# Attention scores of a two-layer trunk: one matmul a head in row halves in place of one matmul over a zero-padded K

### What does this kernel compute?

```python
def sliding_window_attention(q, k, v, sinks):
    ...
    scores = jnp.einsum('bnqhgd,bnkhd->bnhgqk', qb, k_band).astype(jnp.float32) * (HEAD_DIM ** -0.5)
    ...
    scores = jnp.where(mask, scores, -jnp.inf)
    sink = sinks.astype(jnp.float32).reshape(N_KV_HEADS, Q_PER_KV)[None, None, :, :, None, None]
    m = jnp.maximum(jnp.max(scores, axis=-1, keepdims=True), sink)
    p = jnp.exp(scores - m)
    denom = jnp.sum(p, axis=-1, keepdims=True) + jnp.exp(sink - m)
    out = jnp.einsum('bnhgqk,bnkhd->bnqhgd', (p / denom).astype(v.dtype), v_band)
```

### What does the change do?

K is kept once, both key heads on their own 64 partitions. A unit's scores are two matmuls, each of which contracts over the 64 partitions of one head and writes a bank of its own (head h writes bank 4 + h, in every unit), where before unit n wrote both heads side by side into bank 4 + n % 2. The scores of a unit now wait for the maxima of the unit before it, not of the one before that. K's rotation ends in one add over 128 partitions instead of two over 64. The zeroing of K on GpSimd is gone.

```diff
-    KP = at("KP", [P, KV_HEADS, NI[0]], F32)
+    KP = at("KP", [P, NI[0]], F32)
...
-                if n >= 2:
-                    pe.wait_ge(nm_ready, n - 1)
+                if n:
+                    pe.wait_ge(nm_ready, n)
                 kw = sum(rows)
-                dst = PS[0:q, S_BANK + n % 2, 0:2 * kw].rearrange("p (h k) -> p h k", h=2)
-                mm(dst, QF[:, t, qb * P:qb * P + q], KP[:, :, qb * P:qb * P + kw], start=True, stop=True).then_inc(s_ready, 1)
+                for h in range(KV_HEADS):
+                    r = slice(h * HD, (h + 1) * HD)
+                    ins = mm(PS[0:q, S_BANK + h, 0:kw], QF[r, t, qb * P:qb * P + q],
+                             KP[r, qb * P:qb * P + kw], start=True, stop=True)
+                ins.then_inc(s_ready, 1)
...
-                    if l == 0:
-                        dve.wait_ge(kp_zero, 2)
-                    for h in range(KV_HEADS):
-                        r = slice(h * HD, (h + 1) * HD)
-                        ins = v.tensor_tensor(KP[r, h, 0:ni], T3[r, 0:ni], rot[r, :], ALU.add)
-                    ins.then_inc(k_rope, 1)
+                    v.tensor_tensor(KP[:, 0:ni], T3[:, 0:ni], rot, ALU.add).then_inc(k_rope, 1)
...
-                        out=SM[0:q, n % 2, h, 0:kw], in0=PS[0:q, S_BANK + n % 2, h * kw:(h + 1) * kw],
+                        out=SM[0:q, n % 2, h, 0:kw], in0=PS[0:q, S_BANK + h, 0:kw],
...
-            g_.memset(KP[HD:P, 0, :], 0.0).then_inc(kp_zero, 1)
-            pool.wait_ge(kp_zero, 1)
-            g_.memset(KP[0:HD, 1, :], 0.0).then_inc(kp_zero, 1)
-            pool.wait_ge(kp_zero, 2)
```

More of the change, by code:

```diff
@@ L435, in trunk_kernel @@
         ones_set, angle_ready, sine_ready = (sem(n) for n in ("ones_set", "angle_ready", "sine_ready"))
-        tables_ready, kp_zero, fin_ready, out_stored = (sem(n) for n in ("tables_ready", "kp_zero", "fin_ready", "out_stored"))
+        tables_ready, fin_ready, out_stored = (sem(n) for n in ("tables_ready", "fin_ready", "out_stored"))
         dve_chain, pool_chain = sem("dve_chain"), sem("pool_chain")
```

### What does the profiler show before the change?

One profiled execution on the slowest core, in us unless ns is written; L12 is line 12 of the kernel. 1 busy time (PEld: TensorE's weight loads), 2 busy tenths in 40 slices (PEclk: granted clock), 3 DMA queues, 4 the chain that ended last, 5 costly groups with the idle time before them and its releaser, 6 DMA issues.

```text
span 694.1 us, 14617 instructions; the slowest of 8 cores (689.0 to 694.1 us)
## 1 busy us (share of the span) xinstructions
PE 578.7 (83%) x6220; PEld 548.0 (79%) x6220; DVE 416.7 (60%) x891; ACT 235.9 (34%) x484; POOL 77.0 (11%) x65
## 2 busy tenths in 40 slices
PE   0229999289999999939999999987979777598796
PEld 0129999278889999939999999987977667588695
DVE  0998766978665646587888888877235401232112
ACT  1256123023332200237666764366142310122211
POOL 3940305502100000000000000001051000000000
PEclk9759999689999999969999999998999989889999
DMA  7998999997468999944666679999699999979991
GB/s 242 318 338 298 339 319 340 334 327 257 178 245 284 313 311 342 342 164 169 213 227 242 221 225 302 339 329 277 233 287 328 340 360 322 339 247 326 341 342 72
DMA packets 36097, 197.39 MB, mean 284 GB/s; under 512 B 5056, under 2 KB 5440, under 8 KB 19520
## 3 DMA queue, kind: packets, MB, share of 16 engines
q1 hardware_dynamic: 36032, 196.45, 84.2%
HBM read 196.18 MB, written 0.26 MB: 283 GB/s over the span
## 4 chain that ended last, share of the span: by engine, by line
PE 68%; DMA 16%; issue 6%; DVE 5%; SPq 4%; ACT 1%; ACTq 0%; DVEq 0%
PE PS L648 28%; PE PS L628 15%; DMA ADA<-ada 14%; PE PS L629 7%; PE PS L666 6%; PE PS L574 3%; SPq L504 2%; DMA WS<-weights 2%; DVE ADA L971 2%; PE PS L601 1%; PE PS L745 1%; PE PS L585 1%; PE PS L732 1%; PE PS L734 1%; PE PS L733 1%
## 5 line engine op out<-in xcount | busy, mean ns | idle before, releaser
L648 PE MATMUL PS<-HF,WS 128*64 128x66 f32 (+1 forms) x2240 | 155.5, 257 | 18.4 <-issue 14.8
L648 PEld LDWEIGHTS PS<-HF,WS 128*64 128x64 f32 (+1 forms) x2240 | 146.6, 158 | 30.2 <-issue 28.3
L971 DVE CUSTOM_DVE_ANT_0 ADA<-ADA,COND 128x1024 f32<-128x1024 f32 x80 | 107.0, 1363 | 25.8 <-DMA ADA<-ada 25.6
L790 ACT ACTIVATE WH<-WS 128x2048 fp32r<-128x2048 f32 (+1 forms) x44 | 82.2, 1873 | 87.4 <-DMA WS<-weights 86.7
L628 PE MATMUL PS<-H,WH 128*128 128x392 f32 x352 | 105.1, 370 | 4.2 <-DVE H L1033 4.2
L961 DVE TENSOR_TENSOR WL<-WS,WH 128x2048 fp32r<-128x2048 f32 (+1 forms) x44 | 98.1, 2234 | 0.1
L629 PE MATMUL PS<-H,WL 128*128 128x196 f32 x352 | 90.1, 256 | 0.0
L628 PEld LDWEIGHTS PS<-H,WH 128*128 128x128 f32 x352 | 67.7, 192 | 4.6 <-issue 4.6
L629 PEld LDWEIGHTS PS<-H,WL 128*128 128x128 f32 x352 | 68.9, 196 | 0.0
L1301 POOL TENSOR_TENSOR MWM<-MIXW,CST 128x256 f32<-128x256 f32 (+4 forms) x24 | 17.7, 763 | 380.2 <-DMA MIXW<-mixw 319.4
L888 ACT ACTIVATE SM<-SM,NMX 128x257 f32<-128x257 f32 (+2 forms) x48 | 22.5, 469 | 109.4 <-DVE NMX L1226 109.4
(11 more groups left out here) (139 smaller groups left out, 890.3 us busy)
## 6 DMA issues: line engine op xcount, KB each, us to landing
WS<-weights SPq DMA_DIRECT2D x126, 1024.0 KB, 10.2
ADA<-ada SPq DMA_DIRECT2D x96, 512.0 KB, 13.9
WS<-weights SPq DMA_DIRECT2D x8, 768.0 KB, 14.8
LN<-ln SPq DMA_DIRECT2D x2, 1024.0 KB, 14.2
X<-x SPq DMA_DIRECT2D x1, 1296.0 KB, 12.4
MIXW<-mixw SPq DMA_DIRECT2D x2, 512.0 KB, 18.7
MIXB<-mixb SPq DMA_DIRECT2D x1, 784.0 KB, 23.1
CST<-consts SPq DMA_DIRECT2D x1, 768.0 KB, 24.6
```

The source lines that it names most:

```text
L648: ins = mm(PS[p0:p0 + width, 2 * u.slot + j, 0:n], WS[w_slot[b]][:, k, c:c + width], src[:, done + k, c0:c0 + n], start=done + k == 0, sto ...
L790: A(WH[:, piece(b), 0:kt], WS[w_slot[b]][:, 0:kt], ACT.Copy).then_inc(w_hi, 1)
L971: v.tensor_tensor_reduce(tile, tile, COND[:], 1.0, 0.0, ALU.mult, ALU.add, accum_out=ADA_SUM[:, n:n + 1]).then_inc(ada_sum, 1)
```

### What were the times without the change?

| | us |
|---|---|
| median of 3 runs | 717.66 |
| lowest and highest | 702.41, 722.83 |
| time of the profiled execution | 695.92 |
| its span on the slowest core | 694.1 |
| TensorE matmul busy | 578.7 (83%) |
| VectorE busy | 416.7 (60%) |
| ScalarE busy | 235.9 (34%) |
| all DMA | 197.39 MB, mean 284 GB/s |
| scores (L574), 48 matmul instructions | 23.5 |

### What was expected?

TensorE was taken to bound layer 0's attention stretch, DMA layer 1's. Saving 6.1 us, less 2.7 for switching and 1.4 for the first wait, gave 2 us under the median: 715.5 us, range 694 to 721 us.

### Faster or slower?

The kernel now needs 0.88% more time.

The change makes the kernel slower by just under one per cent: the ratio to the kernel before is 1.0088, 95% interval 1.0061 to 1.0114. The median after is 708.08 us (703.49 to 710.34, 17 runs), before 716.99 us (699.48 to 756.81, 17 runs). The executions that are compared have means of 701.4 us before and 707.6 us after.

What follows compares the result with a forecast made beforehand.

Steps and rivals of the forecast that it cites:

- In the steady state that costs nothing: Scores waiting for the previous unit's maximum: no cost, as the maximum is out at 186.2 us, the next scores start at 188.86.
- The first pair of units: First projection of layer 0, starting two units at once: the second waits for copy, two maxima and negation, some 1.4 us.
- Halving: Scores in layer 0: with the two heads' halves side by side, a unit's time halves, saving 6.1 us.
- the price of the switch: Switching the array's division, once a unit: 0.17 us each, taking back 16 x 0.17 = 2.7 us in layer 0.
- The gain of 6.1 - 2.7 = 3.4 us: Layer 0 scores: 6.1 us saved by halves side by side, less 2.7 us for switching the array's division.
- What passes through to the end: Layer 0's net 2 us survives the 13.72 us wait for weights, since TensorE, freeing weight buffers, held DMA back before it.
- the net in layer 0: Layer 0 attention: 6.1 us saved, less 2.7 for switching and 1.4 for the first wait, a gain of 2 us.

### Why was the prediction wrong?

Forecast was a gain of 2 us; measured was a loss of 0.88%, about 6 us. The median of 708.08 us lies between the 694 and 721 us that were forecast only because that range was as wide as the scatter of the kernel before.

**The main cause.** With one bank for each head, the next unit's scores (a unit is one pair of heads and one block of queries) can't be written before VectorE has taken the maximum of the unit before. In layer 0 TensorE, which bounds that stretch, idles five times for it, 6.2 us in all. The stretch from the first to the last scores of layer 0, as the mean of the eight cores of each profiled execution (the last two on another chip), beside the mean time:

| kernel | stretch, us | TensorE idle, us | TensorE busy, us | granted clock | time, us |
|---|---|---|---|---|---|
| before | 87.3 | 0.35 | 86.9 | 0.97 | 701.4 |
| after | 93.2 | 6.2 | 87.0 | 0.95 | 707.6 |
| before, with the longer wait alone | 96.1 | 6.5 | 89.6 | 0.94 | 709.5 (before on that chip: 700.2) |
| row halves alone, on two pairs of banks | 85.8 | 0.3 | 85.5 | 0.97 | 700.6 (before on that chip: 700.2) |

The longer wait alone brings the whole loss, and the row halves alone bring none.

**What the wait costs beyond its idle time.** With the wait alone TensorE is busy 2.7 us longer with the same matmuls, and after the change 1.5 us longer than with the row halves alone. The granted clock accounts for both in size, by an estimate from the table: 86.9 x 0.97 / 0.94 = 89.7 us and 85.5 x 0.97 / 0.95 = 87.3 us. Over the first 10 us of the stretch the clock is 0.76 in the mean before and with the row halves alone, 0.63 after the change and 0.62 with the wait alone. Over the 75 us behind these it is 1.00 on every core of the two kernels without the wait; on three of the cores after the change, and on all eight with the wait alone, it falls once more behind one of the waits, to a mean of 0.95 to 0.98. Two of the waits after the change (core 1), one followed by that fall:

```profile
165.08 0.70 PE L575 MATMUL PS<-KP,QF 64*128 64x256 f32 x4 [1.69 <-DVE NMX L1224]
165.72 3.85 PE L651 MATMUL PS<-HF,WS 128*128 128x196 f32 x12
...
178.50 0.70 PE L575 MATMUL PS<-KP,QF 64*128 64x256 f32 x4 [1.25 <-DVE NMX L1224]
179.13 2.26 PE L651 MATMUL PS<-HF,WS 128*128 128x196 f32 x12
```

Behind the wait of 1.69 us the granted clock was 0.63 until 169.35 us, and 12 projection matmuls took 3.85 us; behind the wait of 1.25 us it was 1.00, and the same 12 took 2.26 us. So the change lost 5.9 us to idle time and some 1.5 us to the clock, and the row halves gave 1.5 us back. The prediction had no term for the clock.

**The step that failed: "In the steady state that costs nothing".** It was said of the wait, and rested on one row: the maximum of a projection's unit, out at 186.2 us, long before the next scores at 188.86. But four of layer 0's sixteen units are started at a spatial mix, 16 small matmuls between two projections, with a projection's unit right behind each. A projection issues the transposes after three of its eight steps, a mix only behind all its matmuls, and the maximum waits for those transposes because they free its buffer. The trace of before held the row that shows it, one unit on:

```profile
190.98 0.35 PEld L585 LDWEIGHTS PS<-CST,SM 68*128 68x128 f32 x4
...
191.60 0.17 DVE L1219 COPY SM<-SINK 68x2 f32<-68x2 f32 x1 [2.42 <-PE PS L585]
...
192.02 1.12 PE L574 MATMUL PS<-KP,QF 128*128 128x512 f32 x2
...
192.48 0.17 DVE L1226 TENSOR_SCALAR NMX<-MX 68x2 f32<-68x2 f32 x1
```

These scores start at 192.02 us, while the maximum of the unit before them begins only at 191.60 and its negation starts at 192.48. Under the new wait they must come later. After the change the waits behind the four mixes of layer 0 were 1.69, 1.25, 1.25 and 0.71 us. At the first of them VectorE had also been busy with the rotation of Q until after the transposes. With a third buffer for the masked scores, which frees the maximum from the transposes, all four waits vanished and only that between the first two units was left.

**The first pair of units: right.** Some 1.4 us were forecast for the one place where two units start together; 1.26 us were measured.

**Halving: right in the mechanism, the price of the switch too small.** The two halves run side by side: a second pair issued behind the first added 0.43 us at 256 columns and 0.34 us at 196, half of the 0.86 and 0.66 us of the full matmuls. But two successive late units took 14.18 us before and 14.17 us after, from the first of these rows to the second, before and then after:

```profile
213.49 0.82 PE L574 MATMUL PS<-KP,QF 128*68 128x392 f32 x2
...
227.67 0.82 PE L574 MATMUL PS<-KP,QF 128*68 128x392 f32 x2
```

```profile
208.58 0.55 PE L575 MATMUL PS<-KP,QF 64*68 64x196 f32 x4
...
222.75 0.55 PE L575 MATMUL PS<-KP,QF 64*68 64x196 f32 x4
```

The 0.76 us that two units should have saved went into a fixed price of the pair, 0.38 us a unit, where the prediction took 0.17 us for the switch of the array's division from the idle time before another division of the array. That the price is the switch fits one more figure: scores that follow the column halves of the outputs (L601) took 0.97 us before (181.40 to 182.37) where they take 0.86 us behind whole-array matmuls, so a change of division was paid there already, and the two units around a mix did save 0.2 us with the row halves alone (10.62 to 10.41 us). The Trainium skill, page TensorEngine Tiling (Array Packing), section Key Properties, says that changing the tiling mode drains TensorE. The trace agrees with a price at the change of mode alone, since a second pair issued right behind the first paid none of it; that the price is a drain is not shown. The gain of 6.1 - 2.7 = 3.4 us that the prediction set against the wait was therefore about nothing in the late units, and 1.5 us over the whole stretch: with the halves alone it was 85.8 us long on average over the eight cores, 87.3 before.

**What passes through to the end: right for the loss.** The prediction let the net in layer 0 pass the wait for weights behind the attention, because TensorE, freeing the weight buffers, holds DMA back before it. That wait was 13.72 us before and 13.07 us after, so it took up little of the loss: a late TensorE frees the weight buffers late, and DMA is late with it. Its share from 190 to 232 us fell from 0.78 to 0.68. For a gain it isn't shown: the 1.5 us of the row halves alone don't appear in the time. In layer 1, where DMA bounds, the wait for the maximum appeared once, 0.9 us.

A second buffer for the row halves isn't free here: with each head in a bank of its own, two units need four banks, and two of these had to be taken from the projections. The Trainium skill, same page, section Gotcha 1: PSUM Pressure, says that different row tiles can't access the same PSUM bank at the same time; no run here shows that, since every kernel with row halves gave each head its own bank.

### What carries over to other kernels?

Before a buffer is given up, follow the new wait at every kind of neighbour in the schedule, not at one: look for the unit whose consumer is released last, and compare its row with the start of the next producer. A wait of TensorE can cost more than its idle time, so read the granted clock behind it too. A matmul that is halved in the row halves saves only what its switch of the array's division leaves, and at 0.38 us for the switch there and back, 256 float32 columns saved nothing between whole-array matmuls. If halves need twice the banks, find the second set first: with two pairs of banks the loss was gone, and with one more buffer behind the maximum all but the first of the waits were.

### What did the runs show of the hardware?

Going from whole-array float32 matmuls to 64-row halves and back cost 0.38 us a unit, as much as the halves saved. At the start of the attention the granted clock is at the lower of TensorE's two levels before and after the change and with each part of it alone: 0.50 of full, 1.2 GHz, behind an idle time of TensorE of 13.6 to 15.2 us. The first pair of halves (256 columns) took 1.22 us there and 0.70 us later, at 1.00. Where TensorE then waited 1.26 us between the first two units, the granted clock over the first 10 us was 0.62 to 0.63, without that wait 0.76 (means of eight cores). Behind a later wait of 1.69 us it fell again on the core shown, from 1.00 to 0.63, and 12 projection matmuls took 3.85 us instead of 2.26.
